# Bf16 weight stores asked for three pieces sooner, cache copies moved into the second layer, second w_in load behind the sample's cache loads

## What was changed

Three edits. The bf16 stores of a piece (`su`, `sd`) stand six slots, so three pieces, sooner in SyncE's order. The four copies of caches stand at slots 328 to 424 (groups 11 to 14 of 18) and no longer at 40 to 136 (groups 2 to 5). The load of the second layer's `w_in` stands behind the sample's second `sv` step and waits for both `kc` and `vc` parts of the first layer's second buffer to have landed.

```diff
             if stored_in(q) == g.i:
-                extra.append((at["up", 2 * p], 2, ("su", p)))
-                extra.append((at["dn", 2 * p], 2, ("sd", p)))
+                extra.append((at["up", 2 * p - 6], 2, ("su", p)))
+                extra.append((at["dn", 2 * p - 6], 2, ("sd", p)))
...
         for l in range(L):
             for d in range(2):
-                extra.append((at["dn", 40 + 64 * l + 32 * d], 4, ("cache", l, d)))
+                extra.append((at["dn", 328 + 64 * l + 32 * d], 4, ("cache", l, d)))
...
-        extra.append((after_in, 3, ("win1",)))
+        extra.append((max(after_in, at["sv", last0.sample, 1] + 1), 9, ("win1",)))
...
                 for i in range(2, 4):
                     cvt_done(sp, i)
+                sp.wait_ge(D_KC[1], 32)
+                sp.wait_ge(D_VC[1], 32)
                 sp.dma_start(out=win_t[:, 0:4, 0:768], in_=win_d[:, 0:4, 0:768]).then_inc(D_WIN[1][0], 16)
```

## The program it belongs to

```python
def _mlp(h, g, w_up, w_down):
    xn = _rmsnorm(h, g)
    a = jax.nn.relu(jnp.einsum('btd,df->btf', xn, w_up))
    return jnp.einsum('btf,fd->btd', a * a, w_down)

for l in range(DEPTH):                                   # DEPTH = 2
    q, k, v, u = _project(hp, ln1[l], w_in[l])           # rmsnorm, 1024 -> 1280, rope on q and k
    a = _prompt_attention(q, k, v, attn_sinks[l])        # window 128
    pm = _pool_mix(u, pos_p, L, pool_w[l], pool_scale[l])
    hp = hp + jnp.einsum('bte,ed->btd', jnp.concatenate([a, pm], axis=-1), w_out[l])
    hp = hp + _mlp(hp, ln2[l], w_up[l], w_down[l])       # 1024 -> 4096 -> 1024
    # the same for the 8 new tokens of each sample sequence, whose keys and values are
    # cache_k[l], cache_v[l] and the new rows
    a = _sample_attention(q, k, v, cache_k[l], cache_v[l], attn_sinks[l])
    ...
    sk.append(jnp.concatenate([cache_k[l].astype(k.dtype), k], axis=1)[:, -WINDOW:])
    sv.append(jnp.concatenate([cache_v[l].astype(v.dtype), v], axis=1)[:, -WINDOW:])
```

## The kernel as it stood

| what | before |
|---|---|
| time, median of 3 (lowest) | 2706.89 us (2706.74) |
| profiled execution: its time, span of its slowest core | 2716.89 us, 2715.3 us (core 2) |
| spans of the other cores | 2690.2 to 2710.8 us |
| TensorE (PE) busy | 2596.2 us, 96% |
| DVE, ACT, POOL busy | 52%, 51%, 27% |
| chain that ended last | PE 83%, DMA 5%, DVE 4%, issue 4%, POOL 2% |
| longest single wait of PE from 264 to 345 us (line 969, for DVE) | 8.7 us |
| DMA share 130 to 264, 345 to 420, 600 to 1000, 1460 to 2715 us | 0.89, 0.81, 0.63, 0.45 |
| bf16 `w_in` of the second layer: asked for, median and longest landing | 1220.9 us, 14.2 and 17.3 us |
| first input projection of the second layer | 1323.9 us |
| first copy of a cache (`oks`) asked for | 296.95 us |

### One profiled run, no edit

How to read it: one execution, slowest core, us unless ns; L and a number is a source line. 1 busy time by engine, 2 the same in 40 slices (tenths; PEclk the granted TensorE clock), 3 DMA queues, 4 the chain that set the end, 5 groups by cost and what they waited for, 6 DMA issues and landing times.

```text
span 2715.3 us, 49136 instructions; the slowest of 8 cores (2690.2 to 2715.3 us)
## 1 busy us (share of the span) xinstructions
PE 2596.2 (96%) x14470; PEld 1296.5 (48%) x14700; DVE 1415.9 (52%) x3223; ACT 1389.1 (51%) x3328; POOL 735.4 (27%) x903
## 2 busy tenths in 40 slices
PE   5899899999999999899999999999999999999998
PEld 2455444444444445454555544444444444444564
DVE  3564545546363635553455556473746456464632
ACT  3554545455454535554455564554545465554643
POOL 2324141322323022322222231413232232323320
PEclk7899999999999999999999999999999999999999
DMA  8498987776665759577845343353434334454754
GB/s 158 77 143 146 201 154 205 179 208 176 148 182 147 191 163 227 150 187 197 224 144 180 133 152 127 124 166 115 160 123 147 119 127 144 132 167 135 191 179 140
DMA packets 158303, 432.37 MB, mean 159 GB/s; under 512 B 25760, under 2 KB 57632, under 8 KB 157216
## 3 DMA queue, kind: packets, MB, share of 16 engines
q1 hardware_dynamic: 132080, 358.07, 41.5%
q0 software_dynamic: 24672, 70.53, 18.1%
q10 hardware_dynamic: 1296, 0.63, 0.1%
HBM read 446.33 MB, written 78.77 MB: 193 GB/s over the span
## 4 chain that ended last, share of the span: by engine, by line
PE 83%; DMA 5%; DVE 4%; issue 4%; POOL 2%; ACT 1%; DVEq 0%; POOLq 0%; SPq 0%; ACTq 0%
PE ps_all L860 29%; PE ps_all L874 29%; PE ps_all L1038 9%; PE ps_all L915 6%; PE ps_all L903 4%; PE ps_all L969 2%; DMA dn_bf<-s_wdn 2%; POOL s_acc L1670 2%; PE ps_all L956 1%; PE ps_all L1015 1%; DVE s_stat L1501 1%; DVE s_P L1381 1%; DMA s_win<-w_in 1%; DMA s_vc<-cv 1%; PE ps_all L926 1%
## 5 line engine op out<-in xcount | busy, mean ns | idle before, releaser
L860 PE MATMUL ps_all<-s_x,s_wup 128*128 128x512 bf16 (+2 forms) x4499 | 1001.0, 363 | 18.5 <-DVE s_x L1397 4.3
L874 PE MATMUL ps_all<-s_aT,s_wdn 128*128 128x512 bf16 (+2 forms) x4542 | 1003.5, 362 | 8.5 <-DVE s_h L1562 4.0
L1562 DVE TENSOR_TENSOR s_h<-s_h,ps_all 128x512 f32<-128x512 f32 (+2 forms) x720 | 460.8, 643 | 909.9 <-PE ps_all L874 726.5
L1281 ACT ACTIVATE ps_all<-ps_all 128x512 f32<-128x512 f32 (+2 forms) x576 | 317.7, 552 | 682.7 <-PE ps_all L860 679.0
L874 PEld LDWEIGHTS ps_all<-s_aT,s_wdn 128*128 128x128 bf16 x4608 | 442.4, 98 | 466.4 <-issue 34.5
L860 PEld LDWEIGHTS ps_all<-s_x,s_wup 128*128 128x128 bf16 x4608 | 442.0, 98 | 467.0 <-issue 41.2
L1670 POOL TENSOR_TENSOR s_acc<-s_acc,s_sq 128x512 f32<-128x512 f32 (+2 forms) x258 | 307.2, 1191 | 278.0 <-ACT s_sq L1185 259.5
L1285 ACT ACTIVATE s_aT<-ps_all 128x512 bf16<-128x512 f32 (+2 forms) x576 | 323.8, 562 | 53.8 <-ACT ps_all L1281 1.5
L1185 ACT ACTIVATE s_sq<-s_h 128x512 f32<-128x512 f32 (+2 forms) x360 | 210.4, 592 | 218.8 <-DVE s_h L1562 129.2
L1038 PE MATMUL ps_all<-s_mix,s_wout 128*128 128x512 bf16 (+2 forms) x1139 | 238.9, 364 | 3.7 <-issue 3.1
L1242 ACT ACTIVATE s_P<-ps_all,s_stat 128x256 bf16<-128x256 f32 x512 | 235.2, 480 | 5.6 <-DVE s_stat L1506 5.1
(11 more groups left out here) (143 smaller groups left out, 1626.8 us busy)
## 6 DMA issues: line engine op xcount, KB each, us to landing
s_wup<-up_bf SPq DMA_DIRECT2D x248, 512.0 KB, 3.7
s_wdn<-dn_bf SPq DMA_DIRECT2D x248, 512.0 KB, 4.7
s_wup<-w_up POOLq DMA_DIRECT2D x40, 512.0 KB, 10.1
s_wdn<-w_dn POOLq DMA_DIRECT2D x40, 512.0 KB, 11.1
s_h<-xT SPq DMA_DIRECT2D x40, 256.0 KB, 7.0
h_mid<-s_h SPq DMA_DIRECT2D x40, 256.0 KB, 10.2
s_h<-h_mid SPq DMA_DIRECT2D x40, 256.0 KB, 4.9
yT<-s_h SPq DMA_DIRECT2D x20, 512.0 KB, 3.1
```

The source lines that it names most:

```text
L860: r = pe.matmul(ps_t[u.bank][:, 0:g.n - g.c0], lhsT=wup_t[p % WR][:, k, (i % 2) * 128:(i % 2) * 128 + 128], rhs=x[:, k, g.c0:g.n], start=( ...
L874: r = pe.matmul(ps_t[u.bank][:, 0:g.n - g.c0], lhsT=wdn_t[p % WR][:, fc, (c % 2) * 128:(c % 2) * 128 + 128], rhs=aT_t[S // 8 % 2][:, fc, 0 ...
L1281: act.activation(out=x, in_=x, func=AF.Relu).then_inc(A_RL, 1)
L1562: dve.tensor_tensor(out=h, in0=h, in1=ps_t[u.bank][:, 0:g.n - g.c0], op=ALU.add).then_inc(FREE[u.bank], 1)
```

## Forecast, written ahead of the run

TensorE, busy 96% of the span, was taken as the bound. Core 2's terms, at most 9.2 + 4.9 + 4.5 = 18.6 us, were cut to about 10 us from 2706.9: 2697 us, range 2688 to 2710.

## On the chip

The edit hardly moved the run time (-0.29%).

The kernel after takes 2699.18 us, the kernel before 2707.78 us (medians of 20 runs each). The ratio is 0.9971 with a 95% interval of 0.9963 to 0.9979: 7.9 us less (0.0029 of 2707.78), between 5.7 and 10.0. That is a small gain, clear of the noise and far from 2%. Some executions of either kernel show a lower granted clock on one die or both and take up to 3193 us; the medians are of all 20 runs, and the ratio compares only the runs without this.

What follows compares the result with a forecast made beforehand.

Steps and rivals of the forecast that it cites:

- the w_in part: First layer's sample: the delayed load leaves the cache loads alone, ending at most 4.5 us of waits, 2 to 3 counted.
- the early stretch: 264 to 345 us: DMA engines full on every core; core 2's TensorE busy 71.8 of 81 us at clock 0.94.
- such a clock term: Core 2, 264 to 345 us: lost clock given back, estimated as 0.06 of 81 us, 4.9 us.
- stores three pieces sooner are 29 us sooner: SyncE's stores: asked for some 29 us sooner at about 9.7 us a piece, mostly done when the buffer falls free.
- its strongest danger: SyncE's queue stops at stores and w_in; two or three new waits of 5 us each give about 2718 us.
- late stores hold GpSimd's queue, and through it TensorE: 264 to 345 us: GpSimd's weight load stood behind a 30.27 us store; pooling windows came late, DVE and TensorE waited (8.7 us).
- what the stores and copies give in the early stretch: Core 2, 264 to 345 us: gives back up to 9.2 us of idle time and 4.9 us of clock.
- Cache copies: First copy, asked for at 297 us, leaves the crowded stretch; in the second layer, DMA share 0.45, copies should cost nothing.
- The discount: Whole kernel: about 10 us taken, not core 2's 18.6, as the profiled execution was 10 us above the median.

## Afterwards

### Why the forecast held, and which of its steps did not

The forecast was 2697 us for a measured 2699.18, about 10 us less for a measured 8.6 between medians (7.9 by the ratio). The total holds; the way it was divided does not.

- **Main cause.** The largest single part of the gain comes from the second layer's `w_in` load, which is no longer in the DMA engines together with the sample's cache loads. Made alone, that edit gave a ratio of 0.9973 (7.3 us less, interval 3.0 to 11.4), against 0.9971 for the whole change; with the cache copies moved as well it gave 0.9972; stores and copies without it gave 0.9985. The two loads of `s_kc` that TensorE awaits in the first layer took 7.9 to 12.1 us to land over the eight cores before and 3.3 to 6.1 us after. In the four kernels with `w_in` at its old place (before, stores alone, copies alone, both) no such load took less than 5.2 us and the longest took 13.3; in the three with `w_in` later none took more than 6.8 us. TensorE's waits for the caches, 1.7 to 4.8 us on every core in the profile before, are zero in the profile after.
- **What of this is not proven.** That the `w_in` load is a cause is shown; that it outweighs the stores is not shown beyond the noise. The intervals overlap (the stores alone gave 6.2 us, 1.9 to 10.6). The medians of the compared runs speak for the order: measured side by side, the `w_in` edit took 2702.9 us, the stores 2704.8 and the copies 2707.0; copies with `w_in` took 2705.1 us, copies with stores 2706.7. The three single gains, 7.3, 6.2 and 2.7 us, add up to 16.2 us where the whole change gave 7.9, so they are not shares of it; whether the parts overlap or the noise does this stays open.
- **Step that was mis-sized: the w_in part.** I counted 2 to 3 us for it, and the edit alone measured 7.3 us, at least 3.0. I left out what follows an idle time: in the 60 us from 1215 us on, the clock of cores 2 and 3 was 0.97 of the full rate, so by an estimate 0.03 of 60 us or 1.8 us came on top of the 4.8 us that core 3 waited for the caches, 6.6 us in all. For the early stretch I had added such a clock term, for this one I had not. The load was also asked for sooner than the 1260 us that I gave, at 1236.5 us on core 4, and landed by 1253 us; its first use was at 1306 us.
- **Step that failed: stores three pieces sooner are 29 us sooner.** On core 4 those of up weights were on average 3.3 us sooner and those of down weights 6.0 us. A piece's load is asked for only when its buffer is free, just ahead of the new place of its store, and takes about 12 us in the median and up to 20.4 us to land; the store then waits in SyncE's queue for that landing (the waits for landing weights from 150 to 420 us rose from 132.6 + 13.1 to 180.9 + 39.8 us). One store came 16.6 us later than before, behind an activation load that waited 28.3 us for a store of activations. The forecast named this blocking as its strongest danger; it cost no net time, but it ate most of the lead. What did help GpSimd's queue is that a store lands faster: the median for down weights from 260 to 345 us is 17.7 to 21.6 us by core with the stores at their own slot and 11.0 to 16.0 us with the stores sooner. The forecast had no such term, and why they land faster stays open.
- **Step that held in mechanism: late stores hold GpSimd's queue, and through it TensorE.** The stores alone measured 0.9977 (1.9 to 10.6 us less). With every store asked for half a piece later than before, the kernel took 14.4 us more (8.7 to 20.1) and GpSimd's waits for stores of up weights on core 2 doubled from 23.1 to 47.3 us. In the profile before, the wait of TensorE grew with the landing of one store across cores: 2.5 us at 22.7 us, 5.4 at 25.8, 8.0 at 28.6, 8.8 at 29.9, 8.9 at 30.2, 8.7 at 30.3, 11.4 at 32.1.
- **Step that was over-sized: what the stores and copies give in the early stretch.** I put 14.1 us on core 2 for it, 9.2 us of idle time and 4.9 us of clock. That came from one execution with large waits: from 264 to 345 us TensorE idled 6.8 us in the mean of the cores, against 3.4 us in the kernel where only the `w_in` load is moved, which is the same up to 1200 us. The whole change has 1.5 us there, and 3.8 us with the stores put back, so the early stores do save idle time; but the ratio only moved from 0.9972 to 0.9971. What they are worth beside the other two edits stays open; 2 to 3 us would not be seen.
- **Cache copies.** Moved alone they gave 0.999 (0.9972 to 1.0008), which is no measurable effect. In the second layer nothing is seen of their cost: from 1320 us on none of the longer waits of TensorE on cores 2 and 4 is for a DMA, and the DMA share of core 2 from 1460 us on is 0.45 before and 0.46 after.
- **The discount.** I took 10 us and not the 18.6 us of core 2, since the profiled execution stood 10 us above the median. That it did not stand for the usual run held. The size was a choice, though, and no row gave it: that a wrong division still gave a total within 2 us of the measured one is in part luck, with the `w_in` part too small and the early part too large.

### What to carry to other kernels

A store in an in-order queue is sooner only by as much as its data and the entries ahead of it allow: before moving one, look for when its source landed and what the queue itself waits for. Keep bulk loads with slack out of the few microseconds in which small loads are awaited; here 2.5 MB that were not needed for another 100 us more than doubled the landing time of 128 KB loads (4.2 and 4.8 us without them, 9.5 and 12.1 us with them on core 4). And size an edit from several executions: one profile showed twice the early idle time of another whose schedule was the same up to there.

### What the runs showed of the hardware

Which core is slow changes from run to run, but mostly one core of each pair (0 and 1, 2 and 3, and so on) is fast and its partner slow. The kernel with stores and copies moved and `w_in` in its old place had spans of 2702.8 and 2688.7, 2701.7 and 2687.0, 2687.6 and 2702.7, 2706.0 and 2689.5 us. Over the compared executions of the kernel before, the faster core of a pair took 2691.5 us and the slower 2704.1 us in the mean; after the change 2686.9 and 2693.7 us. In those of before the partners of a pair differ by 12.6 us in the mean, and cores paired otherwise within a die (0 with 2 or 3, and so on) by about 9 us. The fastest core of all stayed nearly where it was (2686.7 and 2685.3 us) while the slowest went from 2707.5 to 2696.1 us: so the change gains chiefly on the slower partner, 10.4 us against 4.6. (These executions of before and after were not run side by side.) The cores that lost time in the early stretch were nearly always those that waited for the caches later; in the kernel with stores and copies moved, cores 0, 2, 5 and 6 idled 3.6 to 4.9 us in the one and 2.6 to 4.8 us in the other, and cores 1, 3, 4 and 7 at most 0.6 us in either.

What the partners contend for was not tried here. The Trainium skill says in "HBM Reference", section "Specifications (TRN2)", that the two NeuronCores of a domain share its memory bandwidth; the pairing of the spans agrees with that, but no run here had one core of a pair at rest.
